# A hybrid decoder trunk: transposes of the block attention behind another gated half, maxima two heads ahead

## The edit

A third buffer of probabilities, and maxima, negated maxima and sums of their own for three heads. In TensorE's program the transposes and the value products each come one step later, with one more gated half between a head's scores and its transposes. In ScalarE's program the copies come one step later. In VectorE's program the maxima run two heads ahead of the division instead of one.

```diff
+        mp_.append(rm.take(3 * P))
+        m_mx, m_nm, m_rs = (st[:, 32 + 8 * i:38 + 8 * i] for i in range(3))
...
 ScalarE:
-                for s in range(MH + 2):
+                for s in range(MH + 3):
                     if s < MH:
                         moba_exp(s)
                     if 2 <= s <= MH and s % 2 == 0:
                         glu_tanh(s // 2 - 1)
                     if 5 <= s <= 8:
                         unit_split_hi(l, U_UPM, [s - 5])
-                    if 1 <= s <= MH:
-                        moba_pT(s - 1)
+                    if 2 <= s <= MH + 1:
+                        moba_pT(s - 2)
                     if s < 2:
                         unit_split_hi(l, U_GLU + 1, [2 + s])
-                    if s >= 3 and s % 2 == 1:
-                        moba_oT((s - 3) // 2)
+                    if s >= 4 and s % 2 == 0:
+                        moba_oT((s - 4) // 2)
...
 VectorE:
                 def moba_max(h):
                     n = MH * l + h
-                    p, o = mp_[h % 2], 2 * (h % 2)
+                    p, o = mp_[h % 3], 2 * (h % 3)
                     dve.wait_ge(ms_ready, n + 1)
-                    if n >= 2:
-                        dve.wait_ge(ms_tr, n - 1)
+                    if h >= 3:
+                        dve.wait_ge(ms_tr, n - 2)
+                    elif l > 0:
+                        dve.wait_ge(ms_tr, MH * l)
...
                 moba_max(0)
+                moba_max(1)
                 for h in range(MH):
-                    if h + 1 < MH:
-                        moba_max(h + 1)
+                    if h + 2 < MH:
+                        moba_max(h + 2)
                     moba_norm(h)
                     if h % 2 == 1:
                         glu_branch(h // 2)
                     if h < 4:
                         unit_split_lo(l, U_GLU + 1, [h])
-                    if 4 <= h:
+                    else:
                         unit_split_lo(l, U_UPM, [h - 4])
-                    if h >= 3 and h % 2 == 1:
-                        moba_lo((h - 3) // 2)
-                moba_lo(MH // 2 - 1)
+                    if h >= 4 and h % 2 == 0:
+                        moba_lo((h - 4) // 2)
+                for j in range(MH // 2 - 2, MH // 2):
+                    moba_lo(j)
...
 TensorE:
-                for s in range(MH + 2):
+                for s in range(MH + 3):
                     if s < MH:
                         m_scores(s)
                     if 1 <= s <= MH:
                         glu_half((s - 1) // 2, (s - 1) % 2)
-                    if 1 <= s <= MH:
-                        m_tr(s - 1)
-                    if s >= 2:
-                        m_out(s - 2)
+                    if 2 <= s <= MH + 1:
+                        m_tr(s - 2)
+                    if s >= 3:
+                        m_out(s - 3)
```

More of the change, by code:

```diff
@@ L1136, in moba_exp @@
                     act.wait_ge(ms_neg, n + 1)
[L1137 to L1142, removed]
+                    p = mp_[h % 3]
+                    o = 2 * (h % 3)
+                    nc.scalar.activation(p[:, 0:P], p[:, 0:P], ACT.Exp, bias=m_nm[:, o:o + 1], scale=MD ** -0.5,
+                                         accum_out=m_rs[:, o:o + 1])
+                    nc.scalar.activation(p[:, P:3 * P], p[:, P:3 * P], ACT.Exp, bias=m_nm[:, o + 1:o + 2],
+                                         scale=MD ** -0.5, accum_out=m_rs[:, o + 1:o + 2]).then_inc(ms_exp, 1)
                 def moba_pT(h):
@@ L1715, in moba_max @@
                     n = MH * l + h
-                    p, o = mp_[h % 2], 2 * (h % 2)
+                    p, o = mp_[h % 3], 2 * (h % 3)
                     dve.wait_ge(ms_ready, n + 1)
-                    if n >= 2:
-                        dve.wait_ge(ms_tr, n - 1)
+                    if h >= 3:
+                        dve.wait_ge(ms_tr, n - 2)
+                    elif l > 0:
+                        dve.wait_ge(ms_tr, MH * l)
                     link(V.tensor_tensor(p, B[2 + h % 2][:, 0:3 * P], causal[:, :], ALU.add))
-                    V.tensor_reduce(mx[:, o:o + 1], p[:, 0:P], AX.X, ALU.max)
-                    link(V.tensor_reduce(mx[:, o + 1:o + 2], p[:, P:3 * P], AX.X, ALU.max))
-                    V.tensor_scalar(nm[:, o:o + 2], mx[:, o:o + 2], -MD ** -0.5, None, ALU.mult).then_inc(ms_neg, 1)
+                    V.tensor_reduce(m_mx[:, o:o + 1], p[:, 0:P], AX.X, ALU.max)
+                    link(V.tensor_reduce(m_mx[:, o + 1:o + 2], p[:, P:3 * P], AX.X, ALU.max))
+                    V.tensor_scalar(m_nm[:, o:o + 2], m_mx[:, o:o + 2], -MD ** -0.5, None, ALU.mult).then_inc(ms_neg, 1)
                 def moba_norm(h):
                     n = MH * l + h
-                    p, o = mp_[h % 2], 2 * (h % 2)
+                    p, o = mp_[h % 3], 2 * (h % 3)
                     dve.wait_ge(ms_exp, n + 1)
-                    link(V.reciprocal(rs[:, o:o + 2], rs[:, o:o + 2]))
-                    V.tensor_scalar(p[:, 0:P], p[:, 0:P], rs[:, o:o + 1], None, ALU.mult)
-                    V.tensor_scalar(p[:, P:3 * P], p[:, P:3 * P], rs[:, o + 1:o + 2], None, ALU.mult).then_inc(ms_norm, 1)
+                    link(V.reciprocal(m_rs[:, o:o + 2], m_rs[:, o:o + 2]))
+                    V.tensor_scalar(p[:, 0:P], p[:, 0:P], m_rs[:, o:o + 1], None, ALU.mult)
+                    V.tensor_scalar(p[:, P:3 * P], p[:, P:3 * P], m_rs[:, o + 1:o + 2], None, ALU.mult).then_inc(ms_norm, 1)
                 def glu_branch(i):
@@ L2530, in m_tr @@
                     for b in range(3):
-                        last = tr(B[4 + h % 2][:, b * P:(b + 1) * P], mp_[h % 2][:, b * P:(b + 1) * P], ident[:, :])
+                        last = tr(B[4 + h % 2][:, b * P:(b + 1) * P], mp_[h % 3][:, b * P:(b + 1) * P], ident[:, :])
                     last.then_inc(ms_tr, 1)
```

## What the kernel has to compute

```python
s_own = jnp.einsum('bhcd,bhjd->bhcj', q_c, k_own).astype(jnp.float32) * scale
s_own = jnp.where(k_pos[None, :] <= q_pos[:, None], s_own, NEG_INF)
...
p = jax.nn.softmax(logits, axis=-1).astype(v_own.dtype)
...
out = ... + jnp.einsum('bhcj,bhjd->bhcd', p_own, v_own)
```

## The kernel as it stood

| | |
|---|---|
| median of 3 runs | 1900.32 us (1898.48 to 1900.33) |
| the profiled execution | 1900.05 us, span in the trace 1898.3 us |
| PE busy | 1799.7 us (95%) |
| DVE busy | 1430.6 us (75%) |
| ACT busy | 1021.4 us (54%) |
| chain of waits that ended last | PE 77%, DVE 12%, ACT 6%, issue 3% |
| granted TensorE clock | 0.984 |

### Its profile

The page is one execution under the profiler, slowest core; times in us unless marked ns, Lnnn a source line. Parts: engine busy times, 40 slices in busy tenths (PEclk is TensorE's granted clock), DMA queues, the critical chain, the costliest instruction groups (busy, mean ns, idle before and its releaser), DMA issues.

```text
span 1898.3 us, 22383 instructions
## 1 busy us (share of the span) xinstructions
PE 1799.7 (95%) x8935; PEld 1373.1 (72%) x8935; DVE 1430.6 (75%) x1657; ACT 1021.4 (54%) x1170; POOL 234.8 (12%) x227
## 2 busy tenths in 40 slices
PE   7999999998999999998999879999999999999995
PEld 5447766576888764686666768787878787878784
DVE  4798778445555489986855469998989898989895
ACT  4231555345434522244624557777777777777773
POOL 9560002010000258100010010000000000000010
PEclk9999999999999999999999989999999999999998
DMA  7333422066553433342304469999999999999992
GB/s 246 133 133 133 178 89 90 1 214 240 199 183 104 150 133 133 133 165 102 131 4 144 145 250 390 380 389 359 390 362 390 356 391 362 390 357 391 347 392 82
DMA packets 204567, 434.84 MB, mean 229 GB/s; under 512 B 6889, under 2 KB 45937, under 8 KB 204465
## 3 DMA queue, kind: packets, MB, share of 16 engines
q1 hardware_dynamic: 196464, 414.20, 59.8%
q0 software_dynamic: 5136, 17.01, 2.5%
q10 hardware_dynamic: 2864, 2.23, 0.4%
HBM read 422.93 MB, written 10.49 MB: 228 GB/s over the span
## 4 chain that ended last, share of the span: by engine, by line
PE 77%; DVE 12%; ACT 6%; issue 3%; POOL 1%; DMA 1%; ACTq 0%; DVEq 0%; SPq 0%
PE bank L2789 14%; PE bank L2791 14%; PE bank L2790 14%; PE bank L2348 8%; PE bank L2422 4%; DVE split_e L1520 3%; PE bank L2364 2%; PE bank L2368 2%; PE bank L2365 2%; PE bank L2341 1%; PE bank L2592 1%; PE bank L2444 1%; PE bank L2450 1%; PE bank L2446 1%; ACT split_e L991 1%
## 5 line engine op out<-in xcount | busy, mean ns | idle before, releaser
L1520 DVE TENSOR_TENSOR split_e<-ring,split_e 128x2048 fp32r<-128x2048 f32 x264 | 600.5, 2289 | 51.0 <-ACT split_e L991 50.9
L991 ACT ACTIVATE split_e<-ring 128x2048 fp32r<-128x2048 f32 x264 | 503.8, 1919 | 160.6 <-PE bank L2791 153.7
L2789 PE MATMUL bank<-split_e,fx_e 128*128 128x512 f32 x704 | 278.8, 396 | 2.0 <-DVE fx_e L2201 2.0
L2791 PE MATMUL bank<-split_e,fx_e 128*128 128x512 f32 x704 | 274.7, 390 | 0.0
L2790 PE MATMUL bank<-split_e,fx_e 128*128 128x512 f32 x704 | 274.2, 389 | 0.0
L2348 PE MATMUL bank<-ring,hT 128*128 128x512 f32 x384 | 169.8, 600 | 2.4 <-DVE uT L1583 1.9
L2791 PEld LDWEIGHTS bank<-split_e,fx_e 128*128 128x128 f32 x704 | 132.1, 188 | 28.2
L2789 PEld LDWEIGHTS bank<-split_e,fx_e 128*128 128x128 f32 x704 | 132.2, 188 | 28.2 <-DVE fx_e L2201 2.2
L2790 PEld LDWEIGHTS bank<-split_e,fx_e 128*128 128x128 f32 x704 | 132.4, 188 | 26.3
L2789 PE MATMUL bank<-split_e,f_actT_e 128*128 128x512 f32 x352 | 138.7, 394 | 9.6 <-DVE f_actT_e L2209 9.6
L2348 PEld LDWEIGHTS bank<-ring,hT 128*128 128x128 f32 x384 | 72.5, 192 | 92.9 <-issue 91.5
(11 more groups left out here) (571 smaller groups left out, 3225.9 us busy)
## 6 DMA issues: line engine op xcount, KB each, us to landing
ring<-in_moe_w_gate SPq DMA_DIRECT2D x40, 2048.0 KB, 11.4
ring<-in_moe_w_up SPq DMA_DIRECT2D x40, 2048.0 KB, 11.3
ring<-in_moe_w_down SPq DMA_DIRECT2D x40, 2048.0 KB, 11.6
ring<-in_w_in SPq DMA_DIRECT2D x28, 2048.0 KB, 7.6
ring<-in_ffn_w_gate SPq DMA_DIRECT2D x11, 1024.0 KB, 5.2
ring<-in_ffn_w_up SPq DMA_DIRECT2D x11, 1024.0 KB, 7.9
ring<-in_ffn_w_down SPq DMA_DIRECT2D x11, 1024.0 KB, 8.5
ring<-in_ssm_w_glu SPq DMA_DIRECT2D x8, 1024.0 KB, 6.8
```

The source lines that it names most:

```text
L991: nc.scalar.activation(split_e[j % NBUF][:, HI, :], ring[:, s * PIECE + i * HGRP:s * PIECE + (i + 1) * HGRP], ACT.Copy).then_inc(split_hi, 1)
L1520: V.tensor_tensor(split_e[j % NBUF][:, LO, :], ring[:, s * PIECE + i * HGRP:s * PIECE + (i + 1) * HGRP], split_e[j % NBUF][:, HI, :].bitca ...
L2789: mm(bank, a[HI], w[HI], start=first, stop=False)
L2791: return mm(bank, a[LO], w[HI], start=False, stop=last_one)
```

## A guess before measuring

The prediction took the kernel as bound by TensorE nearly everywhere. Per layer, +4.65 us for three pairs, filling 1.8 us sooner and draining 0.6 us later gave +3.5 us; two layers: 1900.3 + 7 = about 1907.3 us, range 1902.5 to 1911.5.

## Measured

The kernel now needs 0.85% more time.

| | before | the change |
|---|---|---|
| median | 1900.35 us (6 runs) | 1915.51 us (1914.50 to 1923.08, 6 runs) |
| ratio to before | | 1.0085 (95% interval 1.0069 to 1.0102) |
| the profiled execution | 1900.05 us, span 1898.3 us | 1923.08 us, span 1921.2 us |
| granted TensorE clock of the profiled execution | 0.984 | 0.975 (0.978 to 0.979 in the other five) |

The change makes the kernel slower by 0.85%, 15.2 us by the medians, about twice the 7 us forecast. The lines of the kernel after stand six further down on TensorE (L2531 is L2537, L2364 is L2370, L2521 is L2527) and four further down in this part of VectorE (L1737 is L1741).

A forecast was written before the change was run, and what follows sets the result against it.

The forecast's parts named there:

- the right new wait: Block attention, odd steps: TensorE's first gated half waits for its bank behind maxima, division and the branch's first operation, 3.0 us.
- the sum for a pair of heads: Block attention: two heads go from 11.31 us to 9.86 + 3.0 = 12.86 us.
- the waits of the transposes for the division: Block attention: moving transposes behind another gated half removes TensorE's waits for VectorE's division, some 1.4 us for two heads.
- the read of bank 0: Gated branch's first operation on VectorE, 0.69 us, now reached only behind maxima needing the scores just issued; maxima and division 2.05 us.
- The 0.25 us put on handing over: Part of the new wait before the gated half, beside 2.05 us and 0.69 us: about 0.25 us.
- The +3.5 us for a layer: One layer's attention: three pairs +4.65 us, pipeline fills about 1.8 us sooner and drains 0.6 us later; +3.5 us.
- the stage behind moves along: Behind the attention: the next stage starts on ScalarE only after the last head's copy, so it shifts by the +3.5 us.
- The strongest way to the other side: Bank read in time, only old waits go, 1.4 us for three or four pairs, two layers: about 1891 us; faster 0.13.

The follow-up runs named there:

- either profile of the change: The profiles of the change and of the same change run once more without an edit, both against the kernel before; medians 1915.51 us and 1918.17 us.

## Review

### Why the prediction was wrong

The prediction named the right direction and the right new wait, and was wrong in size: +7 us forecast, to 1907.3 us with a range up to 1911.5 us, and +15.2 us measured, 1915.51 us. The main cause of the loss is that the maxima of head h+2 were put in front of the gated branch on VectorE, so that TensorE stands still for 2.74 us three times in each layer, waiting for a PSUM bank, and then does the next gated half at a clock that has fallen to 1.2 GHz. With the maxima left one head ahead and all else of the change in place, the kernel took 1891.30 us, less than before (ratio 0.9959, 0.9944 to 0.9973).

The step that failed is the sum for a pair of heads, "from 11.31 to 9.86 + 3.0 = 12.86 us". It priced every gated half at the full clock. The sum lacks a term for the clock behind the wait.

- The step that failed, by the runs. The halves behind a wait took 5.28, 4.45 and 4.40 us where one with nothing in front took 2.89 us: 2.39 + 1.56 + 1.51 = 5.5 us in layer 0, and as much in layer 1. The granted clock in those of layer 0 was 0.50, 0.61 and 0.61, and it had been 1.00 in the whole attention before. With 11 unused products put into each wait, the clock stayed at 1.00, a half took 2.88 us, and the kernel took 1906.48 us against 1918.17 us for the change beside it. So the lower clock makes about 11 us: 11.0 us by the halves of both layers, 11.7 us by the medians, which also hold what the clock did outside the attention, where it differs from run to run. What is left is +6.8 us over 1899.64 us, nearly the +7 us forecast. The Trainium skill, "TensorE: Matmul & The Clock Gate", Part 1, says of the array's clock that "the default state is throttled, and activity releases the throttle". The filled waits agree with it: the clock over the attention was 0.87 without and 1.00 with work in them. The section "Terms" of the same page of the Trainium skill puts the penalty at about the throttled time x (1 - K/N), where K of every N clock pulses pass, so at half of that time for 1.2 of 2.4 GHz. Worked out as the length of each half times what its clock lacks to 1.00, that is an estimate of 0.50 x 5.2 + 0.39 x 4.4 + 0.39 x 4.3 = 6.0 us in layer 0, where the rows of the halves gave 5.5 us.
- The price could have been read in the trace of the kernel before. Behind the attention, in both layers, TensorE waits 2.8 us for ScalarE, and the clock over the eight products behind it was 0.67. They took 5.40 us there, and 3.70 us at a clock of 1.00 with the transposes moved alone:

```profile
295.98 5.40 PE L2606 MATMUL bank<-ring,ones 128*128 128x512 f32 x8 [2.78 <-ACT ring L1215]
```

- That the waits of the transposes for the division go, some 1.4 us for two heads, was right. They don't occur in the trace after, and with the transposes moved alone the attention of a layer fell from 44.5 to 40.1 us, the kernel by 8.3 us.
- That VectorE reaches the read of bank 0 only behind maxima that need the scores just issued was right in its cause, and the 3.0 us put on it were a little too much. The trace shows VectorE idle up to the end of the scores, then maxima, division and the read, and 2.74 us of idle TensorE. The 0.25 us put on handing over were 0.05 us, from the end of the read at 242.23 us to the half at 242.28 us.
- The +3.5 us for a layer, of three slower pairs (+4.65 us), a pipeline that fills 1.8 us sooner and one that drains 0.6 us later, were right for all but the clock. In layer 0 the three pairs cost 10.2 us more than before, of which 5.5 us are the clock, and 4.7 us are left; the pipeline filled 1.9 us sooner and drained 0.6 us later. With the waits filled a layer's attention was 48.1 us long against 44.5 us, +3.6 us. With the change as it is, it was 53.4 and 53.6 us, 8.9 and 9.1 us more.
- That the stage behind moves along was right. In the profile the change is 18.1 us behind at the end of the second attention and 18.9 us just ahead of the wait at the end of the span. By the medians it is 15.2 us in the first comparison and 18.5 us (1918.17 - 1899.64) in the second; why the two are 3 us apart is not known.
- The strongest way to the other side, that the bank is read in time and only the old waits go (about 1891 us), did not happen here; it is just what the transposes alone gave, 1891.30 us.

### What to carry to other kernels

Running an operation further ahead is not free where engines work through their queues in order: here the maxima two heads ahead made VectorE wait for scores while it held the read that freed TensorE's next bank. So go through every operation that stands behind the moved one in its engine's queue, and what each of them frees; moving the branch alone in front cured the bank (0.2 us left) but left 1.6 us for a piece of weights and 2.3 us for a last division, and the kernel no faster than before (1900.03 us against 1899.64 us). And where a TensorE stream that ran at the full clock gets a new wait, look in the trace for a wait of that length and read how the products behind it ran: here 8.2 us of waits in a layer brought another 5.5 us.

### What the runs showed of the hardware

Not every wait costs the clock. The waits of up to 1.2 us before the change left it at 1.00 in both layers; those of 2.74 us brought it down in all six cases of either profile of the change, so that a half took 4.4 to 5.3 us. In between the outcome differed: the kernel with the branch in front had one wait of 2.25 us near the end of each attention, and the clock stayed at 1.00 behind it in layer 0 and was 0.55 over the 3.8 us behind it in layer 1.

Nor does a longer wait always cost it. A wait of TensorE for ScalarE in the stage behind the attention is in every kernel, 2.8 to 2.9 us long in those named here, with eight products of 128x512 behind it. They took 5.40 us in both layers of the kernel before, 3.70 us in both layers with the transposes moved alone, and 3.70 us and 6.75 us with the waits filled. Here are the transposes alone and the fillers, the one in layer 0 and the other in layer 1:

```profile
291.12 3.70 PE L2611 MATMUL bank<-ring,ones 128*128 128x512 f32 x8 [2.78 <-ACT ring L1217]
...
933.68 6.75 PE L2617 MATMUL bank<-ring,ones 128*128 128x512 f32 x8 [2.86 <-ACT ring L1217]
```

The clock over them was 1.00 where they took 3.70 us and 0.54 where they took 6.75 us. So from the length of the wait alone the fall can't be told; what else decides it no run here shows.

The lower clock also begins and ends at different times behind the same wait of 2.74 us: in the first case of layer 0 it lasts from the first product over the whole half, in the second it begins with the third product, in the third it begins at once and ends before the last four. So the same wait costs between 1.5 and 2.4 us more.

Work that nobody needs can be cheaper than waiting: 66 added products of 128x128 with 128x512 took 11.7 us off the kernel, since they kept the clock up. It is a repair only of a wait that shouldn't be there: with the maxima one head ahead, and so without the wait, the kernel took 1891.30 us, with filled waits 1906.48 us.
